# Two transformer blocks, forgetting attention in the mixers: key terms summed once for all four heads

**Trace summary.** How to read it: one execution, slowest core, us unless ns; L and a number is a source line. 1 busy time by engine, 2 the same in 40 slices (tenths; PEclk the granted TensorE clock), 3 DMA queues, 4 the chain that set the end, 5 groups by cost and what they waited for, 6 DMA issues and landing times.

```text
span 2224.5 us, 32378 instructions
## 1 busy us (share of the span) xinstructions
PE 2110.9 (95%) x12176; PEld 1843.6 (83%) x12176; DVE 1543.1 (69%) x2166; ACT 1231.8 (55%) x1977; POOL 50.1 (2%) x64
## 2 busy tenths in 40 slices
PE   7988999989888999989999998999999999989999
PEld 5777888867777888868999987789999997779998
DVE  7558999986558999976555757466566656655665
ACT  4644777765445877755444664554454445454443
POOL 0000000000000000010000000000000001000000
PEclk9998999999998999989999999999999999899999
DMA  6223999973226999964655444345555555133553
GB/s 245 101 84 131 371 358 359 362 293 109 95 79 230 377 366 362 358 221 159 192 182 192 156 145 133 114 152 191 188 171 189 185 194 190 59 114 134 189 190 113
DMA packets 124216, 446.82 MB, mean 201 GB/s; under 512 B 14320, under 2 KB 15472, under 8 KB 123120
## 3 DMA queue, kind: packets, MB, share of 16 engines
q1 hardware_dynamic: 124048, 444.61, 57.7%
HBM read 443.51 MB, written 1.05 MB: 200 GB/s over the span
## 4 chain that ended last, share of the span: by engine, by line
PE 50%; DVE 2%; ACT 2%; issue 1%; DMA 0%; POOL 0%; SPq 0%; DVEq 0%; ACTq 0%
PE bank L681 8%; PE bank L683 8%; PE bank L682 8%; PE bank L639 4%; PE bank L1100 4%; PE bank L1101 4%; PE bank L641 4%; PE bank L640 4%; PE bank L1102 4%; PE bank L2642 1%; PE bank L2624 1%; PE bank L973 1%; PE bank L2796 0%; DVE lo L602 0%; ACT scr L3285 0%
## 5 line engine op out<-in xcount | busy, mean ns | idle before, releaser
L602 DVE TENSOR_TENSOR lo<-stage,hi 128x1024 fp32r<-128x1024 f32 (+1 forms) x834 | 969.5, 1204 | 236.3 <-ACT hi L590 209.7
L590 ACT ACTIVATE hi<-stage 128x1024 fp32r<-128x1024 f32 (+1 forms) x834 | 829.6, 1040 | 218.4 <-PE bank L641 84.5
L681 PE MATMUL bank<-thi,hi 128*128 128x256 f32 x1504 | 427.5, 284 | 5.1 <-DVE tlo L757 3.1
L683 PE MATMUL bank<-thi,lo 128*128 128x256 f32 x1504 | 426.3, 283 | 0.0
L682 PE MATMUL bank<-tlo,hi 128*128 128x256 f32 x1504 | 426.2, 283 | 0.0
L681 PEld LDWEIGHTS bank<-thi,hi 128*128 128x128 f32 x1504 | 289.1, 192 | 8.0 <-issue 6.5
L682 PEld LDWEIGHTS bank<-tlo,hi 128*128 128x128 f32 x1504 | 289.2, 192 | 1.4
L683 PEld LDWEIGHTS bank<-thi,lo 128*128 128x128 f32 x1504 | 289.1, 192 | 0.0
L639 PE MATMUL bank<-hi,thi 128*128 128x512 f32 (+3 forms) x656 | 258.9, 395 | 17.2 <-DVE tlo L757 7.7
L641 PE MATMUL bank<-hi,tlo 128*128 128x512 f32 (+3 forms) x656 | 252.3, 385 | 0.0
L640 PE MATMUL bank<-lo,thi 128*128 128x512 f32 (+3 forms) x656 | 252.0, 384 | 0.0
(11 more groups left out here) (375 smaller groups left out, 2712.6 us busy)
## 6 DMA issues: line engine op xcount, KB each, us to landing
stage<-in_exp SPq DMA_DIRECT2D x384, 512.0 KB, 5.2
stage<-in_ffn SPq DMA_DIRECT2D x264, 512.0 KB, 4.2
stage<-in_wi_a SPq DMA_DIRECT2D x16, 512.0 KB, 5.9
stage<-in_wi_b SPq DMA_DIRECT2D x16, 512.0 KB, 4.6
stage<-in_mem_wkv SPq DMA_DIRECT2D x16, 512.0 KB, 4.9
stage<-in_xwq SPq DMA_DIRECT2D x16, 512.0 KB, 4.0
stage<-in_xwo SPq DMA_DIRECT2D x16, 512.0 KB, 4.5
stage<-in_ssd_xbc SPq DMA_DIRECT2D x12, 512.0 KB, 4.1
```

The source lines that it names most:

```text
L590: a.activation(self.hi[i % NR][:, x:y], self.stage[(2 * i + p) % (2 * NS)][:, :y - x], ACT.Copy).then_inc(*c.tick(("hi", i, p), sem="hi"))
L602: v.tensor_tensor(self.lo[i % NR][:, x:y], self.stage[(2 * i + p) % (2 * NS)][:, :y - x], self.hi[i % NR][:, x:y].bitcast(F32), ALU.subtra ...
L681: t.matmul(out, hi[:, ws], self.thi[:, xs], start=(k == 0), stop=False)
L683: m = t.matmul(out, lo[:, ws], self.thi[:, xs], start=False, stop=(k == 7))
```

**Timings so far.**

| What | Value |
|---|---|
| Time, median of 3 runs | 2224.46 us (2222.46 to 2232.64) |
| Profiled execution: its own time, and its span | 2226.35 us, 2224.5 us |
| Mean granted TensorE clock | 0.972 |
| Busy: TensorE, VectorE, ScalarE | 95%, 69%, 55% |
| Granted clock, 568 to 572 us (unit 3 of layer 1) | 0.52 |
| Chain that ended last: share of TensorE | 50% of the span |

**Computes.**

```python
def forgetting_attention(q, k, v, f_logit, f_bias):
    b, seq, _ = q.shape
    q = q.reshape(b, seq, FOX_HEADS, HEAD_DIM)
    ...
    log_f = jax.nn.log_sigmoid(f_logit.astype(F32) + f_bias.astype(F32))
    cum = jnp.cumsum(log_f, axis=1).transpose(0, 2, 1)
    scale = HEAD_DIM ** -0.5

    def block(i):
        sc = jnp.einsum('bqhd,bkhd->bhqk', q_block(q, i), k, preferred_element_type=F32) * scale
        sc = sc + q_block(cum, i, axis=2)[..., :, None] - cum[..., None, :]
        sc = jnp.where(frame_causal_mask(i, seq), sc, NEG_INF)
        p = jax.nn.softmax(sc, axis=-1).astype(v.dtype)
        return jnp.einsum('bhqk,bkhd->bqhd', p, v)
```

**Modification.** The negated log gates are no longer spread to 128 columns for each head. TensorE makes their running sums over the keys for all four heads at once, in four rows of bank 7 (gates as weights, the triangle as the moving side). VectorE then writes two tiles of four rows and 512 columns, `lb[b]`: row h holds the sums times -8 where column block h - 2b is the head's own, and zero elsewhere. A unit adds them by one product for each bank with four rows of contraction. The heads' scores go in the order 0, 2, 1, 3, so that two that follow one another have different banks and different rows of TensorE (0 to 63 and 64 to 127). The transposes into bank 7 of the latent queries now wait for `lb`.

```diff
+            def forgetting(t, c, banks, heads):
+
+                for b in range(2):
+                    out = banks[b][:, 0:2 * nk]
+                    t.matmul(out, self.identr, bc(self.maskr[:, m + 256 - nk:m + 256], 1, 2), start=True, stop=False)
+                    t.matmul(out, self.ones[0:4, :], r3(lb[b], T)[0:4, :, 0:nk], start=False, stop=False)
+                for j in range(2):
+                    for b in range(2):
+                        x = score(t, banks[b][:, j * nk:(j + 1) * nk], heads[2 * b + j], j == 1)
+                return x
+
             def scores(t, out, h, last):
-                fox = kw.get("fox")
-                m = score(t, out, h, last and not fox)
-                if fox:
-                    m = t.matmul(out, lb[0][:, h * 128:(h + 1) * 128], self.zto[:, 128:128 + nk], start=False,
-                                 stop=last and tt == 0)
-                    if tt:
-                        m = t.matmul(out, lb[1][:, h * 128:(h + 1) * 128], self.zto[:, 0:256], start=False, stop=last)
-                return m
+                return score(t, out, h, last)
...
             t.matmul(self.bank[6][:, 4:8], self.tri, lf[1], start=False, stop=True).then_inc(*c.tick((S, "cums")))
-            self.turn_pe(t, c, S, "q", lambda tt: col(tt, "cq"), 3, (S, "lat", 0), [(S, "cum"), None], b0=6)
+            t.matmul(self.bank[7][0:4, 0:T], lf[0], self.zto[:, 128:384], start=True, stop=False)
+            t.matmul(self.bank[7][0:4, 0:T], lf[1], self.zto[:, 0:T], start=False, stop=True).then_inc(*c.tick((S, "keyed")))
+            self.turn_pe(t, c, S, "q", lambda tt: col(tt, "cq"), 3, (S, "lat", 0), [(S, "cum"), (S, "lb")], b0=6)
...
                 v.tensor_tensor(both, tmp, both, ALU.subtract).then_inc(*c.tick((S, "lf")))
-                for w in c.need(c.last):
-                    v.wait_ge(*w)
-                for tt in range(2):
-                    v.tensor_scalar(r3(R["lb"][tt], 128), bc(lf[tt], 2, 128), -8.0, None, ALU.mult).then_inc(*c.tick((S, "lb")))
                 means(1, 256, 72)
                 yield
             for w in c.need((S, "cums")):
                 v.wait_ge(*w)
             v.tensor_copy(self.st[:, 8:16], self.bank[6][:, 0:8]).then_inc(*c.tick((S, "cum")))
+            for w in c.need((S, "keyed")):
+                v.wait_ge(*w)
+            for b in range(2):
+                v.scalar_tensor_tensor(r3(R["lb"][b], T)[0:4], bc(self.bank[7][0:4, 0:T], 1, 2), -8.0,
+                                       bc(self.ident[0:4, 2 * b:2 * b + 2], 2, T), ALU.mult, ALU.mult).then_inc(
+                    *c.tick((S, "lb")))
```

More of the change, by code:

```diff
@@ L1351, in paired @@
                 return x
-            def scores(t, out, h, last):
-                fox = kw.get("fox")
-                m = score(t, out, h, last and not fox)
-                if fox:
-                    m = t.matmul(out, lb[0][:, h * 128:(h + 1) * 128], self.zto[:, 128:128 + nk], start=False,
-                                 stop=last and tt == 0)
-                    if tt:
-                        m = t.matmul(out, lb[1][:, h * 128:(h + 1) * 128], self.zto[:, 0:256], start=False, stop=last)
-                return m
+            def forgetting(t, c, banks, heads):
[7 more added lines that the diff above has]
+                return x
+            def scores(t, out, h, last):
+                return score(t, out, h, last)
+            kind = {"banked": paired} if "lam" in kw else {"banked": forgetting} if "shift" in kw else {"scores": scores}
             return dict(tt=tt, heads=heads, nk=nk, nb=len(heads) * (tt + 1) // 4, dv=64,
-                        **({"banked": paired} if "lam" in kw else {"scores": scores}), mask=self.maskr[:, m + 256 - nk:m + 256], out=out[tt][:, h0 * 64:(h0 + ng) * 64], **kw)
+                        **kind, mask=self.maskr[:, m + 256 - nk:m + 256], out=out[tt][:, h0 * 64:(h0 + ng) * 64], **kw)
         def vals(src, h0, two=1):
@@ L1374, in mixer_units @@
             units.append(unit(tt, list(range(4)), R["o_fox"], 384, fkT, fqT,
-                              lambda h: (64 * (h // 2), 64 * (h // 2) + 64, h % 2 * T), per=2, scale=0.125, shift=cum[tt], fox=True,
+                              lambda h: (64 * (h // 2), 64 * (h // 2) + 64, h % 2 * T), per=2, scale=0.125, shift=cum[tt],
                               ready=[(S, "fq", "ev"), (S, "fk", "ev"), (S, "cum"), (S, "lb")],
```

**Forecast.** TensorE was taken to set the time around units 3 and 4. Per layer -3.2 - 1.3 + 1.06 + 1.5 + 0.3 gave about -1.6 us, -3.3 for both layers, so 2221.2 us, range 2212 to 2229.

**Effect.** New time over old: 0.997, so close to no change.

| | before | after |
|---|---|---|
| Median, us | 2227.18 (2221.31 to 2232.64, 10 runs) | 2219.10 (2215.66 to 2225.05, 10 runs) |
| Ratio, with its 95% interval | | 0.997 (0.9956 to 0.9985) |
| Profiled execution: time, span, granted clock | 2226.35, 2224.5, 0.972 | 2224.11, 2222.3, 0.972 |

The change makes the kernel faster by 0.3%, 6.7 us by the ratio (3.3 to 9.8). The profiled execution after is one of the longest of its ten, so the two spans differ by only 2.2 us.

The account below looks back on a forecast made before the run.

Parts of the forecast that it names:

- Unit 4: Unit 4 of each layer on TensorE: from 7.10 us to about 3.9, so 3.2 us saved.
- pairing halves the scores: Scores on TensorE: pairing about halves them, as four differential products took 1.13 us; unit 4's four scores to take 1.1.
- Unit 3: Unit 3 of each layer on TensorE: 3.57 us before; masks 0.6, key products 1.06, scores 0.6 after, 1.3 saved.
- The key sums: Added on TensorE in each layer: two products of 256 columns that make the sums, 1.06 us.
- the wait for the spread key terms: TensorE's wait before the transposes into bank 7, behind two VectorE instructions of 512 columns from PSUM: 1.5 us a layer.
- the next projection: Projection of the latent queries: their low parts come about 2 us later and unit 3 is shorter, 0.3 us more waiting.
- the fewer key products: Unit 4 on TensorE: two key products of 512 columns, 2.1 us, in place of eight at 0.53 us each.
- The rival that the time comes and goes with the granted clock alone: Experiments' rival for the whole kernel: the gain is where stretches of half clock happen to fall; no chance given.
- The prediction's way to about 2230 us: Sums, spread and transposes: stall of 3 us a layer, not 1.5, lowering the clock; several us more; no separate chance.

**Why the prediction was right on the time and short on the gain.**

The forecast was 2221 us, a gain of 3.3 us, within half a per cent; the measured median is 2219.1 us, 6.7 us below the kernel before by the ratio (3.3 to 9.8). One line through time and mean granted clock of 100 runs of six kernels (1.32 us less for each 0.001) puts the changed kernel 6.6 us below the kernel before at equal clock (5.6 to 7.6). So the range held, and the gain was about twice the forecast. That the time itself is only 1.9 us off is in part luck: the forecast set out from a median of three runs, 2224.46 us, where ten runs gave 2227.18.

The main cause of the gain is the new order of the products, above all the pairing of the scores: products of queries and keys on rows 0 to 63 and 64 to 127 of TensorE follow one another and run side by side. With the pairing taken out of the changed kernel, four scores of 256 columns took 2.10 us in place of 1.06, and the kernel 2227.07 us, a ratio of 1.0005 to the kernel before; at equal clock it lost 4.5 us, within 1.4, of the changed kernel's gain and kept 2.1. With the old key products kept and put behind the paired scores, the kernel took 2214.92 us, a ratio of 0.9958, at equal clock 7.5 us less. The four-row product adds nothing to that order that could be measured: the changed kernel, with both, stands at 6.6 us. How the 7.5 us divide between pairs and products of one kind standing together no run shows by itself; the rows give about half to each in unit 4.

- Unit 4 (four heads, 256 keys) was to fall from 7.10 to 3.9 us. It fell to 4.00: this step held, with its parts (a four-row product of 512 columns 1.05 us, four scores in pairs 1.06 us). The estimate that pairing halves the scores came from the differential attention's 32-row products and holds for 64 rows. Few rows make a product no quicker: 512 columns took 1.05 us with four rows, where 256 columns took 0.43 to 0.53 with 128. By the Trainium skill, page "TensorE: Matmul & The Clock Gate", section "Part 3: Packing small matmuls — row/col tiling", products on distinct parts of the array run at the same time; the trace agrees, with 1.06 us against 2.10 for four scores. By the same page of the Trainium skill, section "Why this matters for your kernels", a single product with 32 rows takes as long as one with 128; the trace has no 32-row product by itself, and with four rows it shows no less time than with 128.
- Unit 3 (four heads, 128 keys) was to save 1.3 us and saved 1.07 (3.57 to 2.50): held, a little short. Its two four-row products of 256 columns took 0.62 us each, where 0.53 was forecast.
- The key sums were put at 1.06 us of TensorE and took 0.95: held.
- The step that failed is the wait for the spread key terms. It was put at 1.5 us, with 0.3 us more in front of the next projection. The trace shows 0.78 us of idle time and none in front of the projection. The two VectorE instructions that write the key terms take 1.28 us, but the first transposes of the latent queries run beside them (88.64 to about 89.3 us), and the 0.26 us that TensorE used to wait for the evacuation of the cumulative sums vanish behind the key sums. So from the cumulative sums to the end of unit 3 the stretch grew by 0.57 us, where the forecast had 1.56 (1.06 and 1.5 and 0.3 added, 1.3 saved in unit 3).
- The two stretches (from the cumulative sums to the end of unit 3, and unit 4) are then 2.53 us shorter for a layer and 5.1 for both, where 3.3 was forecast. At equal clock 6.6 us within 1.0 were measured, 1.5 more; where that lies was not found. Four other kernels fit their stretches: unpaired 1.7 us by the stretches and 2.1 measured, old key products behind paired scores 7.2 and 7.5, key terms left out 11.4 and 11.1, front left out 8.3 and 8.0.
- The forecast divided the gain wrongly. It gave the pairing of unit 4 about 1 us (four scores of 0.53 us halved) and the fewer key products the rest, 2.2. But a score between key products held TensorE for 0.62 us, and products of one kind that follow each other are closer than mixed ones. So the old key products, only put behind the paired scores, already gave 2.02 us in unit 4. The fewer columns of the four-row products saved another 1.08 there, cost 0.53 in unit 3 (1.97 us with the old key products in that order, 2.50 with the new ones), and the front that makes them costs 1.64 us (3.36 against 1.72 us from the cumulative sums to unit 3). That order alone made the two stretches 3.62 us shorter in each layer, the whole change 2.53.
- The rival that the time comes and goes with the granted clock alone fell: at equal clock the five kernels stand apart by up to 9 us, as their stretches do. But the clock is as large as the effect in any single run: 0.005 of granted clock is 6.6 us. It bears on the ratios too, as the unpaired kernel's mean clock was 0.9718 and that of the kernel before 0.9736.
- The prediction's way to about 2230 us was a stall of 3 us with a fall of the clock behind it. The stall was 0.78 us. The clock did fall behind unit 3: in the profiled execution it was 0.82 for the 19.4 us up to unit 4 in both layers, against 1.00 and 0.91 before, and this took 3.2 and 1.8 us. But over the runs the changed kernel's mean clock was no lower, 0.9742 against 0.9736, and with the front left out, so without the stall, the clock fell there in both layers as well. So nothing shows that the stall brings it down.

Open is what the front costs in the end time. With it left out the kernel was 1.4 us below the changed one at equal clock, within 1.4, where the traces have 3.3 us less in front of unit 3; its median was no lower, 2220.06 us.

**What to carry to other kernels.**

When two ideas come in one change, measure each alone: here the new order of the products gives the whole gain without the new algebra, and by the traces the algebra adds work in front that takes back what it saves. Products with few rows of contraction are no shorter by themselves; they gain when neighbours in the order use other rows of the array and other banks. Products with the same number of rows are better kept together than mixed with others. Compare kernels at their granted clock when the effect is as small as here. Before a new wait is priced, look at what its engine can still do beside it: here the transposes covered part of it.

**What the runs showed of the hardware.**

- Changing the number of rows between products costs time: in a row of equal 128-row products of 256 columns they are 0.43 us apart, and the first behind the 64-row scores 0.53 (108.01 to 108.54, old key products behind paired scores). In the kernel before, where the two kinds alternate, a 64-row score took 0.62 us and a key product 0.53. Two unpaired scores in a row took 1.05.
- Four 64-row products of 256 columns took 1.06 us when neighbours used different rows and banks, and 2.10 when they did not.
- The granted clock of one kernel differs between runs (0.968 to 0.981 for the kernel before), and most of the spread of its times goes with it (four fifths of the variance of 41 runs); 1.32 us for each 0.001.
- A VectorE instruction that multiplies two inputs, one of them from PSUM, over 512 columns on four partitions took 0.64 us (1.28 for two), more than the 0.38 us of the one that it replaces, with one input from SBUF on 128 partitions.
